# Sharing the input projection's quarters among the pairs of a sparse attention by their number of block groups

## What was changed

The debt of a turn is no longer the same for all pairs. A pair's share is weighted with 2 plus its number of groups (one to four), so 3 for the shortest pairs and 6 for the longest. The number of quarters, 30 for the shares of the first 30 pairs, stays, and two more still go out of the same stock in the first two turns.

```diff
-                    debt += rate / len(groups)
+                    debt += (rate if isinstance(rate, float) else rate[k - 1]) / len(groups)
                     adv(int(debt))
                     debt -= int(debt)
...
-    attention(NSA, (last - state['q']) / (len(NSA) - 2))
+    weight = [2 + (pr['nb'] + 1) // 2 for pr in NSA]
+    whole = sum(weight[:len(NSA) - 2])
+    attention(NSA, [(last - state['q']) * w / whole for w in weight])
     adv(last)
```

## What the kernel has to compute

```python
u = x @ w_in                                     # 1024 tokens, 7308 columns
...                                              # conv, sliding window, retention
kcmp, vcmp = compress(kc, ...), compress(vc, ...)
o_cmp = softmax(q kcmp - slopes * distance) vcmp
sel = top 8 of 16 blocks of 64 keys, by the compressed attention's weights
o_slc = softmax over the selected blocks         # 'sel' below
o_win = softmax over a window of 512 keys        # 'win' below
o = gt[0] * o_cmp + gt[1] * o_slc + gt[2] * o_win
...
merged = sum over branches of sigmoid(merge_gate[b]) * y[b]; merged @ w_out
```

## Baseline

| what | before |
|---|---|
| median of 3 runs | 2037.89 us (2036.02 to 2039.51) |
| the profiled execution, its own time | 2039.4 us |
| span of its trace | 2037.6 us |
| PE (TensorE) busy in the span | 1965.0 us (96%) |
| DVE (VectorE) busy in the span | 1344.1 us (66%) |
| stretch 740 to 815 us: PE / DVE busy, granted clock | 72.17 / 57.11 us of 75, 1.00 |
| stretch 815 to 875 us: PE / DVE busy, granted clock | 57.60 / 44.73 us of 60, 1.00 |
| stretch 875 to 902 us: PE / DVE busy, granted clock | 23.32 / 19.78 us of 27, 0.94 |
| granted clock of 890 to 900 us | 0.83 |

### Profiler output for the unedited kernel

The page is one execution under the profiler, slowest core; times in us unless marked ns, Lnnn a source line. Parts: engine busy times, 40 slices in busy tenths (PEclk is TensorE's granted clock), DMA queues, the critical chain, the costliest instruction groups (busy, mean ns, idle before and its releaser), DMA issues. The chain is left out here.

```text
span 2037.6 us, 32116 instructions
## 1 busy us (share of the span) xinstructions
PE 1965.0 (96%) x9339; PEld 1463.1 (72%) x9340; DVE 1344.1 (66%) x2574; ACT 922.2 (45%) x1597; POOL 620.1 (30%) x406
## 2 busy tenths in 40 slices
PE   8999999999999999989999979999999999899995
PEld 7887787877768766657756637777777777677762
DVE  2794643444106777779857838888778887688856
ACT  2111221234211344450023337777767777677753
POOL 2443232332322211001122533333323333233334
PEclk9999999999999999999999989999999999999998
DMA  6123211222622210057680477999999999999967
GB/s 202 46 69 94 83 42 52 62 70 59 156 75 83 76 52 27 19 181 244 205 322 32 169 258 240 314 372 341 330 343 309 361 338 318 323 329 329 332 180 213
DMA packets 170609, 389.59 MB, mean 191 GB/s; under 512 B 27904, under 2 KB 100897, under 8 KB 145824
## 3 DMA queue, kind: packets, MB, share of 16 engines
q1 hardware_dynamic: 131312, 300.08, 40.7%
q0 software_dynamic: 30000, 71.66, 14.2%
q10 hardware_dynamic: 9216, 16.78, 2.2%
HBM read 337.53 MB, written 80.79 MB: 205 GB/s over the span
## 5 line engine op out<-in xcount | busy, mean ns | idle before, releaser
L646 PE MATMUL a_bank<-x_hi,w_hi 128*128 128x512 f32 x928 | 372.9, 402 | 0.0
L646 PE MATMUL a_bank<-x_hi,w_lo 128*128 128x512 f32 x928 | 362.4, 391 | 0.0
L646 PE MATMUL a_bank<-x_lo,w_hi 128*128 128x512 f32 x928 | 361.5, 390 | 0.0
L2213 DVE TENSOR_TENSOR u_lo<-w_gu,u_hi 128x1024 fp32r<-128x1024 f32 x225 | 268.3, 1220 | 42.5 <-ACT u_hi L1896 40.8
L1896 ACT ACTIVATE u_hi<-w_gu 128x1024 fp32r x225 | 230.6, 1066 | 22.4 <-SPq L1447 21.9
L2228 DVE TENSOR_TENSOR d_lo<-w_d,d_hi 128x1024 fp32r<-128x1024 f32 x152 | 179.4, 1222 | 84.8 <-ACT d_hi L1998 84.8
L581 POOL CAST w_hi<-w_raw 128x1024 fp32r<-128x1024 f32 x56 | 64.6, 1153 | 560.7 <-PE a_bank L646 560.7
L1715 PE MATMUL e_bank<-u_hi,x_g_hi 128*128 128x512 f32 x450 | 208.3, 463 | 0.0
L646 PEld LDWEIGHTS a_bank<-x_hi,w_hi 128*128 128x128 f32 x928 | 174.3, 188 | 40.6 <-issue 6.1
L646 PEld LDWEIGHTS a_bank<-x_hi,w_lo 128*128 128x128 f32 x928 | 174.2, 188 | 37.8
L646 PEld LDWEIGHTS a_bank<-x_lo,w_hi 128*128 128x128 f32 x928 | 174.5, 188 | 33.9 <-issue 0.5
(11 more groups left out here) (374 smaller groups left out, 3565.4 us busy)
## 6 DMA issues: line engine op xcount, KB each, us to landing
w_gu<-in_moe_wg SPq DMA_DIRECT2D x64, 1024.0 KB, 8.5
w_gu<-in_moe_wu SPq DMA_DIRECT2D x64, 1024.0 KB, 27.5
w_d<-in_moe_wd SPq DMA_DIRECT2D x64, 1024.0 KB, 25.8
w_raw<-in_w_in SPq DMA_DIRECT2D x53, 512.0 KB, 3.9
gates<-gate_out ACTq DMA_DIRECT2D x64, 256.0 KB, 2.0
g_sb<-gates SPq DMA_DIRECT2D x16, 1024.0 KB, 5.2
acc_odd<-zero POOLq DMA_DIRECT2D x9, 512.0 KB, 13.3
work<-in_w_out SPq DMA_DIRECT2D x4, 1024.0 KB, 8.2
```

What stands on the lines that cost most here:

```text
L646: ins = pe.matmul(bank[h][:, :], w[:, c % 2, k, :], x[:, k, cols], start=(k == 0 and j == 0), stop=(k == KD - 1 and j == 2))
L2213: dve.tensor_tensor(up_part(u_lo[j]), up_weights(slot, j), up_part(u_hi[j]).bitcast(F32), ALU.subtract).then_inc(u_lo_dve, 1)
```

## Expected

TensorE was taken to bound the stretch where the change acts; 4 us lost in empty turns less 2 us of hidden waits made 2 us slower, 2039.9; the forecast was 2039.5 us, range 2035 to 2044.

## On the chip

About level: a run takes 0.49% more time than it did.

| | before | with the change |
|---|---|---|
| median of 6 runs | 2037.79 us (2036.02 to 2039.51) | 2047.87 us (2044.65 to 2049.06) |
| ratio, 95% interval | | 1.0049 [1.0039, 1.0060] |
| span of the profiled execution | 2037.6 us | 2046.9 us |
| attention's end (first projection behind it) | 902.21 us | 914.52 us |
| third score of block 0 to first score of block 3 | 690.00 to 738.85: 48.85 us | 690.76 to 741.48: 50.72 us |

The kernel is 10.1 us slower. TensorE's total work is the same; the page after (its head and the first line of part 1) has it busy 3.9 us longer than before, in a span that is 9.3 us longer.

The account below looks back on a forecast made before the run.

Parts of the forecast that it names:

- The three empty turns cost 4 us in all: Blocks 0 and 1: turns 0, 3 and 6 get no quarter, so TensorE waits 1 to 1.5 us in each.
- A slow clock behind these waits: Early empty turns: no cost given; a half-speed stretch was named only behind the attention's last long wait, and should stay.
- the strongest way to faster: VectorE runs ahead, hiding early gaps; the moved quarter absorbs the long wait and slow clock: 3 to 5 us, 2034; faster 0.08.
- Some 2 us won from quarters between the groups of a pair: From block 4 on, quarters between groups hide 6 of 16 waits of 0.3 us for ScalarE's copy: 2 us.
- The last quarter stays ahead of the last score: Attention's end: last quarter moves from pair 27 to pair 28's second group; the 1.86 us normalization wait stays.

## Looking back

### Why the prediction was wrong

The change made the kernel 10.1 us slower (2047.87 against 2037.79 us); 2039.5 us was forecast, with 2044 as the upper end. The main cause is three turns of the sparse attention (a turn is the work of one pair of heads) that were left without a quarter of the input projection, 12 matmuls that take TensorE 2.8 to 2.9 us. With only those three quarters moved to late turns, in the kernel before, it took 2048.49 us, as much as the whole change; with the three put back and the other uneven shares of the change kept, it took 2036.20 us. The direction and the waits in the three turns were forecast. Their size was not, and the slow clock behind them was left out.

- *The three empty turns cost 4 us in all*: this is the term that was mis-sized. With only these three quarters moved the kernel took 10.3 us more than before (2048.49 against 2038.16 us). Each turn was put at 1 to 1.5 us, below the 1.9 us that the prediction had worked out as the most for block 1, the second 128 queries (VectorE's 3.5 us less TensorE's 1.6 us), and less was expected in block 0, the first. Measured, each empty turn has two waits in a row, for the maximum before the next score and for the normalization before the next transposes. Together they were 3.47, 1.92 and 2.10 us, which is 6.6 us more than the 0.85 us of waits there before. So two of the turns cost the whole 1.9 us or a little more, and the first one, in block 0, cost the most: one normalization there takes 1.7 us instead of 0.34 while GpSimd splits the next weights. It did so in the kernel before as well (1.74 us), where a quarter hid most of it; its row there could have priced this turn.
- *A slow clock behind these waits* was put at nothing. TensorE's granted clock fell to half behind the waits of two of the three turns, for about 2.7 us more. The prediction named that slow clock for the attention's end, and did not ask whether new waits would bring it about elsewhere.
- *VectorE cannot hide an empty turn by running ahead* (the strongest way to faster was that it would): this held. A turn's maximum starts only when its score is there, and TensorE scores only one pair ahead, so VectorE's slack in the turns with a quarter (up to 3.4 us idle, until the next score was there) does not carry over. Filling the three turns with matmuls of a quarter's length that nobody needs made the stretch from the third score of block 0 to the first of block 3 1.4 us shorter than leaving them empty (49.34 against 50.72 us).
- *Some 2 us won from quarters between the groups of a pair, by hiding 6 waits for ScalarE's copy*: the gain is about as large as forecast, but the waits are not shown to be its source. With the three quarters put back the kernel took 2.0 us less than before (interval 0.4 to 4.3 us), and in its trace the attention up to its last score was 1.0 us shorter. The waits for ScalarE's copy fell only from 16 to 14 there (5.1 to 4.6 us), and to 12 with the whole change (3.9 us), so that the size came out is luck as far as the runs show.
- *The last quarter stays ahead of the last score, and the long wait for the normalization behind it stays*: right. The wait was 2.19 us, where it was 1.86 before.
- *A step that was not seen*: quarters that come later also move the splitting of weights on GpSimd against VectorE's work. At 774 us the two met, and a table on VectorE that takes 0.82 us took 2.97 us; TensorE's waits of 0.71 and 0.56 us followed. The kernel with only the three quarters moved has the same two waits, and it needs 152.30 us from the first score of block 3 to the last score, where the change needs 151.28: the uneven shares won about 1 us of that back.

### What to carry to other kernels

Filler work that keeps the main engine busy has a floor in each turn: what the slower engines need between a request and its answer. Before spreading it by weight, round the shares to whole pieces and look for turns that get none; an even spread with one piece in every turn can be better than a fairer average. Price an empty turn by the whole shortfall of the slower engine in that very turn, with the longest instructions that the trace shows there even where they are hidden now, and by the slow clock behind the waits. Here two waits of a turn came to 1.9 to 3.5 us, and the slow clock to 1.3 to 1.4 us where it fell.

### What the runs showed of the hardware that was not expected

TensorE's clock fell to 1.2 GHz after short waits. In the first empty turn the engine was idle for 1.25 us, worked for about half a microsecond and was idle for 2.22 us; the next matmuls ran at half speed until 698.6 us. Behind the waits of 1.11 and 0.81 us it fell as well, and behind 1.51 and 0.59 us it did not. Behind one and the same kind of wait at the attention's end, 1.9 to 2.2 us long, the stretch at half speed differed from trace to trace: none with only the three quarters moved, about 7 us with the change (a clock of 0.67 from 900 to 910 us), and longer with the three put back (0.55 from 890 to 900 us). Its length was not explained here, and no difference between kernels was ascribed to it.

Some of VectorE's instructions take longer while GpSimd splits weights beside them. These rows of the change (start, us, instruction) are from the timeline of all engines:

```profile
773.27 1.03 POOL L583 CAST w_hi<-w_raw 128x1024 fp32r<-128x1024 f32 x1 [15.56 <-PE a_bank L648]
773.42 1.17 DVE L1206 TENSOR_SCALAR reg_s<-reg_s,rden,gate_n 128x512 f32<-128x512 f32 x1
774.39 2.40 POOL L585 TENSOR_TENSOR w_lo<-w_raw,w_hi 128x1024 fp32r<-128x1024 f32 x1
774.51 2.97 DVE L1162 TENSOR_TENSOR reg_a<-a_const,sel_pen 128x640 f32<-128x640 f32 x1
```

The normalization of 128x512 takes 0.55 us alone and took 1.17 us beside the cast; the table of 128x640 takes 0.82 us alone and took 2.97 us, ending behind GpSimd's subtraction, which had begun 0.12 us earlier. The Trainium skill, page "SBUF — State Buffer", section "Who interferes with whom", says that VectorE and GpSimd share a pair of ports under an exclusive lock, and that a VectorE instruction with two inputs in SBUF contends with a GpSimd one that reads SBUF. The last two rows agree: 2.97 us is close to the rest of GpSimd's 2.40 us plus the 0.82 us of the work itself (3.10 us).
